# Holding back expert gathers until the gather two places ahead has landed

### What is the reference?

```python
def _peer(h, w_peer_q, peer_subkeys, peer_u, peer_v):
    ...
    sub = jnp.einsum('thpc,hpkc->thpk', q, peer_subkeys.astype(jnp.float32))
    sv, si = lax.top_k(sub, PEER_TOPK)
    ...
    top_v, top_pos = lax.top_k(cand, PEER_TOPK)
    expert_ids = jnp.take_along_axis(cid, top_pos, axis=-1)
    gates = jax.nn.softmax(top_v, axis=-1)
    ...
        ug = jnp.take(peer_u, ic, axis=0, mode='clip').astype(jnp.float32)
        act = jax.nn.gelu(jnp.einsum('ced,cd->ce', ug, tc.astype(jnp.float32)), approximate=False)
        vg = jnp.take(peer_v, ic, axis=0, mode='clip').astype(jnp.float32)
        return jnp.einsum('ce,ced->cd', gc * act, vg)
```

### Which lines change?

GpSimd waits, before it issues gather n, until gather n - 2 has signalled from all 16 DMA engines. The other waits stay. Of the two v halves at the end, the first is issued once gather 29 has landed, the second once the u half of gather 30 has.

```diff
+AHEAD = 2
...
+            def landed(n):
+
+                if n >= 0:
+                    expert_in(pool, n)
+
             for n in range(GATHERS - LATE):
                 if n in IDS_AT:
                     pool.wait_ge(ids_ok, IDS_AT.index(n) + 1)
                 if n >= SLOTS:
 
                     pool.wait_ge(pe_y, n - SLOTS + 1)
+                landed(n - AHEAD)
                 pool.indirect_dma_start(expert(n), None, peer_uv,
                                         bass.IndirectOffsetOnAxis(ap=ids[:, n:n + 1], axis=0))\
                     .then_inc(in_expert[n % SLOTS], 16)
...
             for i in range(LATE):
                 n = GATHERS - LATE + i
                 pool.wait_ge(pe_y, n - SLOTS + 1)
+                landed(n - AHEAD)
                 pool.indirect_dma_start(expert_u(n), None, half_rows,
...
             for i in range(LATE):
+                landed(GATHERS - AHEAD - 1 + i)
                 pool.indirect_dma_start(expert_v(GATHERS - LATE + i), None, half_rows,
```

### Where does the old version spend its time?

How to read it: one execution, slowest core, us unless ns; L and a number is a source line. 1 busy time by engine, 2 the same in 40 slices (tenths; PEclk the granted TensorE clock), 3 DMA queues, 4 the chain that set the end, 5 groups by cost and what they waited for, 6 DMA issues and landing times.

```text
span 251.8 us, 2991 instructions; the slowest of 8 cores (249.5 to 251.8 us)
## 1 busy us (share of the span) xinstructions
PE 153.4 (61%) x1146; PEld 88.7 (35%) x1146; DVE 144.9 (58%) x336; ACT 49.0 (19%) x99; POOL 67.0 (27%) x76
## 2 busy tenths in 40 slices
PE   6679999399878978997567151642333333333331
PEld 3249976378666745753325020100000000000000
DVE  0476577893978486142108988864444444444644
ACT  2243152405133054301111003100000000000030
POOL 0488430803316000000003720542222222320000
PEclk9999999979988999999677866555555555555555
DMA  7999999999999999999999999999999999999910
GB/s 217 316 302 347 327 335 327 333 364 314 354 333 337 358 336 349 336 331 340 333 342 351 323 346 340 342 332 344 325 333 342 344 346 344 331 333 344 323 70 21
DMA packets 9248, 80.34 MB, mean 319 GB/s; under 512 B 1033, under 2 KB 1161, under 8 KB 2066
## 3 DMA queue, kind: packets, MB, share of 16 engines
q1 hardware_dynamic: 4176, 46.29, 54.6%
q0 software_dynamic: 4896, 33.56, 39.0%
q10 hardware_dynamic: 162, 0.30, 0.5%
HBM read 80.02 MB, written 0.13 MB: 318 GB/s over the span
## 4 chain that ended last, share of the span: by engine, by line
DMA 42%; DVE 25%; PE 19%; issue 6%; ACT 5%; POOL 1%; SPq 1%; POOLq 0%; DVEq 0%; ACTq 0%
DMA experts<-peer_uv,ids 18%; DMA slot<-wmid 11%; DMA experts<-peer_uv,late_ids 9%; PE PS L823 6%; DVE acc L524 4%; DMA packed<-pack 3%; DVE experts L728 3%; PE PS L809 3%; PE PS L801 2%; PE PS L1011 2%; DVE win_lo L530 1%; DVE ht L565 1%; PE PS L752 1%; ACT win_hi L402 1%; DVE hT_lo L568 1%
## 5 line engine op out<-in xcount | busy, mean ns | idle before, releaser
L1011 PE MATMUL PS<-experts,wsel 128*32 128x256 f32 x256 | 34.6, 634 | 62.1 <-DVE wsel L731 58.0
L728 DVE CUSTOM_DVE_ANT_0 experts<-experts,PS 128x1024 f32<-128x1024 f32 x32 | 39.0, 1220 | 30.7 <-DMA experts<-peer_uv,ids 30.2
L353 POOL DMA_INDIRECT experts<-peer_uv,ids x30 | 28.6, 954 | 102.4 <-DVE ids L699 52.7
L1011 PEld LDWEIGHTS PS<-experts,wsel 128*32 128x32 f32 x256 | 6.5, 140 | 90.2 <-DVE wsel L731 84.4
L341 POOL TENSOR_TENSOR win_lo<-slot,win_hi 128x1024 fp32r<-128x1024 f32 x8 | 19.6, 2452 | 36.4 <-ACT win_hi L402 36.3
L823 PE MATMUL PS<-win_hi,hT_hi 128*128 128x512 f32 x48 | 22.1, 461 | 5.6 <-DVE win_lo L530 3.8
L879 PE MATMUL PS<-slot,csilr 128*32 128x256 f32 x256 | 17.2, 413 | 8.4 <-DMA slot<-wmid 8.4
L474 ACT ACTIVATE act_w<-dots 128x1 f32<-128x1 f32 x32 | 6.5, 203 | 80.3 <-DVE dots L728 80.3
L524 DVE SCALAR_TENSOR_TENSOR acc<-slot,csil,acc 128x512 f32<-128x512 f32 x28 | 21.1, 752 | 1.0
L823 PE MATMUL PS<-win_lo,hT_hi 128*128 128x512 f32 x48 | 20.6, 428 | 0.0
L823 PE MATMUL PS<-win_hi,hT_lo 128*128 128x512 f32 x48 | 20.5, 426 | 0.0
(11 more groups left out here) (187 smaller groups left out, 213.6 us busy)
## 6 DMA issues: line engine op xcount, KB each, us to landing
slot<-wmid SPq DMA_DIRECT2D x11, 2048.0 KB, 26.4
slot<-win SPq DMA_DIRECT2D x8, 1280.0 KB, 37.7
slot<-ada SPq DMA_DIRECT2D x4, 2048.0 KB, 34.1
slot<-wmid SPq DMA_DIRECT2D x2, 1024.0 KB, 25.8
hn<-x SPq DMA_DIRECT2D x1, 1024.0 KB, 5.6
packed<-pack SPq DMA_DIRECT2D x1, 536.0 KB, 8.4
skT<-skt SPq DMA_DIRECT2D x1, 512.0 KB, 28.1
experts<-peer_uv,ids POOLq DMA_INDIRECT x30, 24.3
```

The source lines that it names most:

```text
L353: pool.indirect_dma_start(expert(n), None, peer_uv, bass.IndirectOffsetOnAxis(ap=ids[:, n:n + 1], axis=0))\
L728: dve.tensor_tensor_reduce(out=u, in0=u, in1=PS[:, 2048:3072], scale=1.0, scalar=0.0, op0=ALU.mult, op1=ALU.add, accum_out=dots[:, n:n + 1 ...
L1011: last = mm(quad(2, 0, j), wsel3[:, n, :], expert_v(n)[:, QC * j:QC * j + QC], start=n == 0, stop=n == GATHERS - 1)
```

### What were the times without the change?

| what | value |
|---|---|
| median of 3 runs | 253.45 us (253.14 to 254.13) |
| the profiled execution's own time | 253.57 us |
| its span, slowest of 8 cores | 251.8 us (249.5 to 251.8) |
| DMA traffic of the core | 80.34 MB, mean 319 GB/s |
| weights on the hardware queue | 46.29 MB, 54.6% of 16 engines' span |
| gathers on the software queue | 33.56 MB, 39.0% of 16 engines' span |
| TensorE, VectorE, ScalarE, GpSimd busy | 61%, 58%, 19%, 27% |
| first and last gather issued | 134.6 us, 221.3 us |
| chain that ended last | DMA 42%, VectorE 25%, TensorE 19% |

### Faster or slower?

New time over old: 1.0757, so slower.

The changed kernel takes 272.99 us as a median of 4 runs (270.94 to 274.66), the kernel before 253.79 us beside it: 7.6% slower, ratio 1.0757 with a 95% interval of 1.0719 to 1.0795. The profiled execution has a span of 272.5 us on its slowest core, core 5; the slowest core before had 251.8 us, so the two traces differ by 20.7 us. In two of the five executions of the last experiment, its profiled one among them, half of the chip's cores ran disturbed and slow: its time is that of the other three, and its profile is read on cores 4 to 7, which were not disturbed in it.

The account below looks back on a forecast made before the run. From 145 us to the end the DMA engines were taken as the bound. About 5 us over some 28 gathers plus half a microsecond for the split halves, on about 253.4 us, gave 258.5 us, range 252.5 to 267 us.

Parts of the forecast that it names:

- the size of the loss per gather: Gather phase, two in flight: a period of 3.3 us instead of 3.11 us, 0.2 us more for each gather.
- the prediction's own sum over 28 gathers: Gather phase: 0.2 us lost per gather over some 28 gathers, about 5 us in all.
- The part of the loop without bytes: From a landing to the next gather's first bytes: rows gave about 3.0 us, estimated at 3.3 to 4.2, taken as 3.5.
- the final store's 1.8 us: Nearest row for a gather's own transfer latency: the final store, 128 KB, 1.8 us from issue to landing.
- the prediction's own formula: Period with two gathers in flight, half of loop plus one transfer: (3.5 + 3.11)/2 = 3.3 us.
- The early gathers cost nothing, since weights fill the engines until about 145 us: Gathers before about 145 us: holding them back adds no time, as weights keep the DMA engines full.
- The split halves at the end: Late half gathers at the kernel's end: too short to cover the loop, half a microsecond added.
- The rival named in the prediction: Gather phase: loop stays below 3.11 us, two gathers feed every engine, about 253.4 us; chance of within 0.5%: 0.2.

Follow-up runs that it names:

- the last experiment: Two small GpSimd operations put between the landing wait and the issue of every gather, against the changed kernel with two outstanding: 278.61 us, ratio 1.0969 to the kernel before.

### Why was the prediction wrong?

The prediction had the direction and its cause right: the gather phase is bound by the DMA engines, no byte is saved, and holding gathers back makes a loop of landing, issue and transfer that cannot keep the engines full. It gave 258.5 us, from 252.5 to 267 us. The kernel took 272.99 us.

**The main cause of the measured outcome** is that two outstanding gathers, issued and not yet landed, do not keep the 16 engines fed. Over the gather phase they went from 99 to 100% busy at 337 to 340 GB/s to 84 to 90% at 278 to 292 GB/s (range of the eight cores), and a landing every 3.11 us became one every 3.65 us on the slowest core. The number of outstanding gathers alone decides: with the same waits and three gathers outstanding the kernel took 254.2 us (ratio 1.0016, interval 0.9988 to 1.0043), with two 273.0 us, with one 356.0 us.

**The step that failed** is the size of the loss per gather. The prediction took 3.5 us from a landing to the next gather's first bytes, added one transfer of 3.11 us, and halved: a period of 3.3 us, 0.2 us over the engines' pace. The period between issues was 3.68 us on the mean of the cores, 0.57 us over it. With 0.57 us the prediction's own sum over 28 gathers would have come to about 270 us, so this term makes most of the miss. Two things are in it.

- The part of the loop without bytes was too small. With one gather outstanding the period was 6.38 us for whole rows and 5.09 us for half rows; the difference is 0.5 MB, so 3.8 us of the loop hold no bytes. Of these, 0.76 us pass from the landing to the issue, where the prediction had 0.30 us; the issue takes the 0.94 us that it had; that leaves 2.1 us, where it had the final store's 1.8 us. Much of the 0.76 us is in the code: with the wait for the landing put in front of the wait for TensorE instead of behind it, the issue started about 0.25 us after the landing. Put into the prediction's own formula, 3.8 us give (3.8 + 3.11) / 2 = 3.46 us, about two fifths of the error of 0.38 us. They lie within the 3.3 to 4.2 us that the prediction gave for this part. Its upper end would have made the period 3.66 us and the time about 269 us, so the range ended below what its own estimate allowed.
- The other 0.22 us have no term in the formula. It charges each gather one transfer at the engines' pace, and otherwise the two share the loop without touching each other. But a gather alone landed 5.5 to 5.6 us after its issue, with two outstanding after 6.5 us. Counted from the lone gather the effect is larger: half of its loop is 3.19 us, so a loop that is merely shared would have cost 0.08 us per gather, and the other 0.49 us go with the longer landing. That this is not fixed latency was shown from both sides. With the gap before the issue shortened by half a microsecond the period fell by 0.06 us, and with the gap lengthened by 0.64 us it grew by 0.1 us, while the landing time moved the other way, by 0.3 to 0.4 us each time. With half the bytes two outstanding gathers cost each other 0.4 to 0.5 us instead of 1.0 us.

**"The early gathers cost nothing, since weights fill the engines until about 145 us"** was right on the weights and wrong on the gathers. From 140 to 145 us the engines were still 97% busy, but from 145 to 150 us only 62%, at 231 GB/s, where they had been busy 100% at 354 GB/s: before, an engine that was done with its weights went on into gathers that were queued already; now it finds at most two. On the mean of the eight cores the dot product of gather 10 came 5.1 us later, of which at most 0.9 us go back to a later first issue. The prediction's sum ran over 28 gathers and so charged most of these with 0.2 us each; they paid about 0.4 us each.

**The split halves at the end** were put at half a microsecond. The stretch from gather 29 to the end grew by 1.3 us between the two slowest cores, and by 2.9 us on the mean of the eight.

**The rival named in the prediction**, that two gathers keep every engine fed, at 253.4 us, did not come about with two. It did with three: then a gather lands after 8.6 us, and with 0.76 us to the next issue the loop is 9.4 us, just three periods of 3.1 us.

The Trainium skill ("DMA: Bandwidth & Descriptors", section "Anatomy of one DMA — SWDGE (gpsimd) path") gives for one DMA issued from GpSimd a fixed part of about 2.0 us plus the bytes at 436 GB/s; by our estimate from these figures that is 4.4 us for 1 MB and 3.2 us for 0.5 MB. The traces come near it for a gather alone when they are counted from the end of the issue instruction (0.94 us): 4.6 us to landing, and 3.4 us with half rows. Counted from the start of the issue they are 5.5 and 4.3 us, 1.1 us over. With two outstanding it is 5.6 us from the end of the issue, and what the page gives for one DMA then no longer holds.

What stays open is which resource the two gathers share to their cost. Each landing waits for the last of 16 engines of its core, and all eight cores draw on HBM at the same time; a slow engine and a loaded memory would both make the landing longer, and more so with more bytes. The 16 signals of each landing are in the traces, and they narrow this. For whole rows, gathers 9 to 29, the first signal came 4.99 us after the start of the issue with one gather outstanding and 5.78 us with two, the last 5.59 and 6.56 us. So about 0.8 us of the 1.0 us are there already at the first engine, and some 0.2 us at most are left for uneven engines. For half rows the first signal came at 3.72 us both times, and only the last moved, from 4.31 to 4.67 us. What slows all engines alike with whole rows was not isolated. The same page ("Latency and other measured facts") says that HBM's access latency rises with its load; no run here varies the load of the other cores on its own, so none can show it.

### What carries over to other kernels?

A cap on outstanding transfers is sized from the loop, landing to issue to landing, divided by the time that the engines need for one transfer; but measure the landing time with the transfers outstanding together, not alone. Here the lone loop (6.4 us) over the pace (3.1 us) says that two nearly suffice, but two cost 7.6%, and three cost nothing that could be measured. Under a full queue the time from issue to landing (24.3 us here) says nothing of the loop, and the shortest transfer in the page does not size it either. A run with a single transfer outstanding gives the part without bytes; only runs at the cap itself and one above it show what the transfers do to each other.

### What did the runs show of the hardware that was not expected?

- The order of two waits in front of a gather on GpSimd matters: with the wait for the landing behind the wait for TensorE 0.76 us passed from landing to issue, with it in front about 0.25 us.
- With one gather of 1 MB outstanding on each of the eight cores, its bytes took 2.6 us (an estimate: about 400 GB/s, from two periods that differ by 0.5 MB), while with the engines full a gather needs 3.11 us, at 337 to 340 GB/s a core.
- A gap made half a microsecond shorter came back as a landing some 0.3 us longer, and one made 0.64 us longer as a landing some 0.4 us shorter: a change to a fixed part of a loop is worth only a part of itself where the transfers already stand in each other's way.
- A second gather outstanding delayed even the first of the 16 engines' signals by 0.8 us with rows of 8 KB; with rows of 4 KB the first signal did not move, and the last came 0.4 us later.
